# Two-block hybrid model in one kernel: first norm's squares on ScalarE, and another order of weight cuts, gate rows and delta-rule operations

### What is the reference?

```python
mod = c_act @ w_ada + b_ada                       # 48 columns of 128 per layer
shift1, scale1, gate1, shift2, scale2, gate2 = jnp.split(mod, 6, axis=-1)
h = modulate(rms_norm(x, norm1_g), shift1, scale1)
... = jnp.split(h @ w_in, split_points, axis=-1)  # rq, rk, rv, ...
...
# gated delta rule, per chunk of 64 tokens and head
lmat = jnp.where(strict, jnp.einsum('nbhid,nbhjd->nbhij', kb, k) * decay, 0.0)
amat = lmat + jnp.eye(CHUNK, dtype=f32)
u = lax.linalg.triangular_solve(amat, v * beta[..., None], ...)
w = lax.linalg.triangular_solve(amat, kb * jnp.exp(gc)[..., None], ...)
attn = jnp.einsum('nbhid,nbhjd->nbhij', q, k) * decay
```

### Which lines change?

It does the following, all in the order of instructions and in the engine that does them.

- The squares of the first norm are taken by ScalarE with an accumulated sum, where VectorE took its statistics; the two roots stand after the sixth and the eighth of VectorE's first sixteen modulations. The first four groups of weights are rounded and cut between the features.
- In the two first mixers, weights are rounded and cut ahead of the waits of the decay chain, and the splitting of the forgetting rows moves to the start of the forgetting attention.
- The gate rows of the down product stand after its first step, and ScalarE rounds weights ahead of them.
- In the delta rule, the product for the inverse (`c_u`) stands ahead of that for the scores (`c_att`), both tiles' first inverses stand ahead of their second levels' masks (`c_um`), and ScalarE copies the selection matrix.

```diff
--- before.py
+++ after.py
@@ -968,9 +968,9 @@
                     else:
                         block(u, (S, "conv", l, n))
                         block(g, (V, "val", "up", l, n))
-                    if n == 9:
+                for i, _ in enumerate(row_steps(f"down{l}", g_pair, KF, lambda k: V["g", "up", l, k // 2])):
+                    if i == 0:
                         gate_rows(f"down{l}")
-                rows_product(f"down{l}", g_pair, KF, lambda k: V["g", "up", l, k // 2])
                 site(f"down{l}")
 
             def block(at, freed):
@@ -1113,6 +1113,7 @@
                             pe.wait_ge(*S["c_conv", "cv", h0 + 2])
                             four(("c_vt", c), turn_of(lambda j: cc.v[:, h0 + j, v.tk]), S, "c_vt", c)
                             pe.wait_ge(*V["c_parts"])
+                            pe.wait_ge(*S["c_sel"])
                             four(("c_kb", c), lambda j, o: rows_of(o, h0 + j, 0, v.tk), V, "c_kb", c)
 
                             def diff(j, o):
@@ -1123,9 +1124,9 @@
                         for t in range(TT):
                             c, v = (half, t), chains[half, t]
                             pe.wait_ge(*V["c_kb", c])
+                            four(("c_u", c), mm_of(lambda j: cc.k[:, h0 + j, v.tk], lambda j: v.kb[:, j, :]), V, "c_u", c)
                             four(("c_att", c), mm_of(lambda j: cc.k[:, h0 + j, v.tk], lambda j: cc.q[:, h0 + j, v.tk]),
                                  V, "c_att", c)
-                            four(("c_u", c), mm_of(lambda j: cc.k[:, h0 + j, v.tk], lambda j: v.kb[:, j, :]), V, "c_u", c)
                             yield
                     else:
                         for t in range(TT):
@@ -1380,14 +1381,17 @@
                 pair = pair_of[sec]
                 if sec in eps_of:
                     for t in range(TT):
-                        act.wait_ge(*V["spread", sec, t])
+                        if sec != "start":
+                            act.wait_ge(*V["spread", sec, t])
                         go(norm.std[t], norm.square[t] if sec not in LN_SITES else norm.mean_var[t][:, 1:2], ACT.Sqrt,
-                           "std", sec, t, bias=eps_of[sec])
+                           "std", sec, t, bias=eps_of[sec], scale=1.0 / D if sec == "start" else 1.0)
                         act.wait_ge(*V["root", sec, t])
                         for n in range(2):
                             go(norm.y0[:, t, n * 512:(n + 1) * 512], x_tok[:, t, n * 512:(n + 1) * 512], ACT.Identity,
                                "y0", sec, t, n, bias=norm.shift[t] if sec in LN_SITES else 0.0, scale=norm.root[t])
                     for k in range(KD):
+                        if sec == "start" and k in (0, 2, 4):
+                            round_weights(1 + k // 2)
                         act.wait_ge(*V["y32", sec, k])
                         go(pair[0][:, k, :], norm.y32[:, k % 2, :], ACT.Copy, "h_hi", sec, k)
                         if between is not None and k % 2:
@@ -1459,6 +1463,7 @@
                 log_sigmoid(t3, la)
                 go(t3, t3, ACT.Ln, "gla_ln", l, bias=one_col)
                 yield
+                round_weights(limit(end_of[f"rk{l}", 2]))
                 for j in range(2):
                     act.wait_ge(*V["gla_d", l, j])
                     c4 = one.t_a[:, 512 + j * T:512 + (j + 1) * T].rearrange("p (n i) -> p n i", n=4)
@@ -1562,6 +1567,7 @@
                     round_weights(limit(end_of[g]))
                     act.wait_ge(*V["val", "up", l, n])
                     go(g_hi[:, 2 * n:2 * n + 2, :], ffn.cval[n % 2], ACT.Copy, "hi", "up", l, n)
+                round_weights(limit(group_at(f"down{l}", 0)))
                 gate_rows(f"down{l}")
                 site(f"down{l}", KF)
 
@@ -1687,6 +1693,8 @@
                     yield
                     act.wait_ge(*M["c_cols"])
                     go(cc.cols, whole("c_cols")[:, 0:48].rearrange("p (a w) -> p a w", a=TT), ACT.Copy, "c_cols")
+                    act.wait_ge(s_tab, TABLES["c"])
+                    go(cc.sel[0:40, :, :], heads_of(CC("sel_c"), 8)[0:40, :, :], ACT.Copy, "c_sel")
                     yield
 
                 def front(half, part_of):
@@ -1791,9 +1799,12 @@
 
             act.wait_ge(s_c, 16)
             act.activation(c_row, c_row, ACT.Silu).then_inc(*S("c_act"))
+            act.wait_ge(s_x, 16)
+            for t in range(TT):
+                act.wait_ge(*S.newest())
+                act.activation(norm.y0[:, t, :], x_tok[:, t, :], ACT.Square, accum_out=norm.square[t]).then_inc(*S("square", t))
             act.wait_ge(*V["consts"])
             act.wait_ge(s_in, 32)
-            act.wait_ge(s_x, 16)
             for at in range(n_stages):
                 if at == 0:
                     site("start", 0)
@@ -1867,15 +1878,18 @@
             def cut_weights(upto):
 
                 while cut[0] < len(loads) and group_of.get(cut[0], -1) <= upto:
-                    s = cut[0]
-                    if s in ada_of:
-                        modulate(s, *ada_of[s])
-                    else:
-                        n = group_of[s]
-                        dve.wait_ge(*HI[n])
-                        dve.tensor_tensor(cut_lo[slot_of[n]], raw[s % RAW_SLOTS][:, :, :],
-                                          cut_hi[slot_of[n]].bitcast(F32), ALU.subtract).then_inc(*LO(n))
-                    cut[0] += 1
+                    take_load()
+
+            def take_load():
+                s = cut[0]
+                if s in ada_of:
+                    modulate(s, *ada_of[s])
+                else:
+                    n = group_of[s]
+                    dve.wait_ge(*HI[n])
+                    dve.tensor_tensor(cut_lo[slot_of[n]], raw[s % RAW_SLOTS][:, :, :],
+                                      cut_hi[slot_of[n]].bitcast(F32), ALU.subtract).then_inc(*LO(n))
+                cut[0] += 1
 
             def modulate(s, l, m):
 
@@ -1999,6 +2013,8 @@
                         V.also("h", sec, k - 1)
                     return
                 for k in range(KD + 1):
+                    if sec == "start" and k in (3, 5, 7):
+                        cut_weights(k // 2)
                     if k < KD:
                         dve.wait_ge(*M["turned", sec, 1, k // 2])
                         ts(norm.y32[:, k % 2, :], halves(("turn", sec, k // 2))[:, k % 2, :], gain_of[sec][:, k:k + 1],
@@ -2069,6 +2085,7 @@
                 scan(cum, ones, lf)
                 ts(ncum, cum, -1.0, ALU.mult)
                 yield
+                cut_weights(limit(end_of[f"rk{l}", 2]))
                 log_sigmoid(la, la, t3, t2, "gla_ln", l)
                 ts(la, la, 1.0 / 16.0, ALU.mult)
                 for j in range(2):
@@ -2079,9 +2096,6 @@
                        ALU.subtract, "gla_d", l, j)
                 dve.wait_ge(s_tab, TABLES[f"one{l}"])
                 ts(one.sel[0:36, :, :], heads_of(C1("sel"))[0:36, :, :], 1.0, ALU.mult)
-                for parts, rows in ((one.rows_parts, cum), (one.rows2_parts, ncum)):
-                    two_rows(parts[0:36, :], one.c_parts[0:4, 3 * T:4 * T], one.c_parts[0:4, 4 * T:5 * T], rows,
-                             "fox_cum", l)
                 yield
 
             def retention(l):
@@ -2127,6 +2141,9 @@
                 yield from gated("gla", l, lambda h: vcol(f"gla_g{l}"), one.gg, 4)
 
             def fox(l):
+                for parts, rows in ((one.rows_parts, one.rows), (one.rows2_parts, one.rows2)):
+                    two_rows(parts[0:36, :], one.c_parts[0:4, 4 * T:5 * T], one.c_parts[0:4, 5 * T:6 * T], rows[0:4, :],
+                             "fox_cum", l)
                 yield
                 yield
                 norm_inverse(("fq", l))
@@ -2372,7 +2389,6 @@
                     yield
                     dve.wait_ge(s_tab, TABLES["c"])
                     dve.wait_ge(*S["c_cols"])
-                    ts(cc.sel[0:40, :, :], heads_of(CC("sel_c"), 8)[0:40, :, :], 1.0, ALU.mult)
                     two_rows(cc.parts[0:40, :, :], cc.hi_parts[0:8, 0:4, :], cc.hi_parts[0:8, 4:8, :], cc.rows[0:8, :, :],
                              "c_parts")
                     tt(cc.egb, cc.egc[1], cc.bec[1], ALU.mult)
@@ -2407,11 +2423,14 @@
                         for t in range(TT):
                             c, v = (half, t), chains[half, t]
                             dve.wait_ge(*S["c_dexp", c])
-                            tt(v.att, four("c_att", c), v.dec, ALU.mult, "c_att", c)
                             tt(v.U, four("c_u", c), v.dec, ALU.mult, "c_u", c)
                             tt(v.um0, v.U, bc(cc.levels[:, 0, :], 4), ALU.mult)
                             tt(v.Xt, bc(B("ident"), 4), v.um0, ALU.subtract, "c_xt", c, 0)
-                            tt(v.um, v.U, bc(cc.levels[:, 1, :], 4), ALU.mult, "c_um", c, 1)
+                            tt(v.att, four("c_att", c), v.dec, ALU.mult, "c_att", c)
+                            if t == TT - 1:
```

(12 more changed lines are left out.)

### What does the profiler show before the change?

One profiled execution on the slowest core, in us unless ns is written; L12 is line 12 of the kernel. 1 busy time (PEld: TensorE's weight loads), 2 busy tenths in 40 slices (PEclk: granted clock), 3 DMA queues, 4 the chain that ended last, 5 costly groups with the idle time before them and its releaser, 6 DMA issues.

```text
span 2334.7 us, 37283 instructions
## 1 busy us (share of the span) xinstructions
PE 2189.7 (94%) x15122; PEld 2014.1 (86%) x15122; DVE 1533.3 (66%) x2046; ACT 1151.7 (49%) x1514; POOL 11.0 (0%) x24
## 2 busy tenths in 40 slices
PE   1899999989899999999999899999999899989998
PEld 1788999987788999988997889977997798869986
DVE  6767687775767677765555786546554875567545
ACT  2545544553545555654443755435443754445443
POOL 0000000000000000000000000000000000000000
PEclk9999999999999999999999999999999999989998
DMA  7556755764556654555554356544554321126550
GB/s 276 216 190 220 241 197 182 232 225 139 202 190 220 236 194 164 193 189 193 184 166 151 121 180 237 186 139 177 194 189 145 119 91 55 55 91 230 187 189 31
DMA packets 109915, 409.30 MB, mean 175 GB/s; under 512 B 12305, under 2 KB 12305, under 8 KB 108209
## 3 DMA queue, kind: packets, MB, share of 16 engines
q1 hardware_dynamic: 107568, 392.22, 49.3%
q0 software_dynamic: 2176, 14.71, 1.7%
HBM read 405.83 MB, written 1.05 MB: 174 GB/s over the span
## 4 chain that ended last, share of the span: by engine, by line
PE 76%; DVE 14%; ACT 5%; issue 3%; DMA 1%; DVEq 0%; SPq 0%; ACTq 0%
PE psum L635 16%; PE psum L636 16%; PE psum L637 16%; PE psum L714 5%; PE psum L715 5%; PE psum L716 5%; DVE cut_lo L1876 2%; DVE work L1820 2%; ACT work L1285 2%; DVE work L1831 2%; DVE work L1827 1%; DMA raw<-in_stream 1%; PE psum L1079 1%; ACT cut_hi L1294 1%; DVE x_tok L1820 1%
## 5 line engine op out<-in xcount | busy, mean ns | idle before, releaser
L1876 DVE TENSOR_TENSOR cut_lo<-raw,cut_hi 128x1024 fp32r<-128x1024 f32 x649 | 780.0, 1223 | 473.1 <-ACT cut_hi L1294 472.1
L635 PE MATMUL psum<-h_hi,cut_hi 128*128 128x256 f32 x3328 | 958.9, 288 | 24.4 <-DVE cut_lo L1876 17.5
L636 PE MATMUL psum<-h_lo,cut_hi 128*128 128x256 f32 x3328 | 948.9, 285 | 0.0
L637 PE MATMUL psum<-h_hi,cut_lo 128*128 128x256 f32 x3328 | 947.8, 285 | 0.0
L1294 ACT ACTIVATE cut_hi<-raw 128x1024 fp32r<-128x1024 f32 x649 | 665.6, 1053 | 479.3 <-PE psum L637 250.8
L635 PEld LDWEIGHTS psum<-h_hi,cut_hi 128*128 128x128 f32 x3328 | 645.2, 194 | 34.4 <-issue 20.0
L636 PEld LDWEIGHTS psum<-h_lo,cut_hi 128*128 128x128 f32 x3328 | 645.1, 194 | 1.0 <-issue 1.0
L637 PEld LDWEIGHTS psum<-h_hi,cut_lo 128*128 128x128 f32 x3328 | 644.3, 194 | 0.0
L714 PE MATMUL psum<-cut_hi,g_hi 128*128 128x512 f32 x656 | 259.4, 395 | 4.6 <-DVE cut_lo L1876 3.0
L715 PE MATMUL psum<-cut_lo,g_hi 128*128 128x512 f32 x656 | 258.0, 393 | 0.0
L716 PE MATMUL psum<-cut_hi,g_lo 128*128 128x512 f32 x656 | 257.9, 393 | 0.0
(11 more groups left out here) (174 smaller groups left out, 1878.8 us busy)
## 6 DMA issues: line engine op xcount, KB each, us to landing
raw<-in_stream SPq DMA_DIRECT2D x745, 512.0 KB, 4.3
work<-in_ln_rows POOLq DMA_DIRECT2D x6, 1024.0 KB, 5.2
work<-in_tab POOLq DMA_DIRECT2D x2, 1664.0 KB, 7.2
work<-in_tabc POOLq DMA_DIRECT2D x1, 1088.0 KB, 6.5
x_tok<-in_x POOLq DMA_DIRECT2D x1, 1024.0 KB, 10.2
work<-in_taba POOLq DMA_DIRECT2D x1, 1024.0 KB, 5.0
out<-x_tok SPq DMA_DIRECT2D x1, 1024.0 KB, 3.9
work<-in_c_row SPq DMA_DIRECT2D x1, 512.0 KB, 3.9
```

The source lines that it names most:

```text
L635: pe.matmul(out, hi, pair[0][:, k, :], start=first, stop=False)
L636: pe.matmul(out, hi, pair[1][:, k, :], start=False, stop=False)
L637: third = pe.matmul(out, lo, pair[0][:, k, :], start=False, stop=last)
L1876: dve.tensor_tensor(cut_lo[slot_of[n]], raw[s % RAW_SLOTS][:, :, :], cut_hi[slot_of[n]].bitcast(F32), ALU.subtract).then_inc(*LO(n))
```

### What were the times without the change?

| what | value |
|---|---|
| time, median of 3 runs (lowest to highest) | 2331.94 us (2325.91 to 2338.24) |
| the profiled execution: its own time | 2336.48 us |
| its span in the trace | 2334.7 us |
| TensorE products busy | 2189.7 us, 94% of the span |
| VectorE busy | 1533.3 us, 66% |
| ScalarE busy | 1151.7 us, 49% |
| weight remainders on VectorE (`cut_lo`) | 649, mean 1223 ns |
| weight roundings on ScalarE (`cut_hi`) | 649, mean 1053 ns |
| VectorE products of 128x512 in `work` | mean 711 ns |
| TensorE's granted clock | 0.974 of full speed |

### What was predicted before the run?

TensorE, busy 94% of the span, was taken to bound the kernel, gains coming from its idle stretches: 13.5 (start) + 8 (decays) + 2.5 (delta rule) + 0.5 (gate rows) = 24.5 us, so 2307 us, range 2294 to 2321.

### What happened to the run time?

Change in run time: -0.78%.

The changed kernel takes 2314.46 us (median of 5 runs, 2311.22 to 2317.48) against 2334.93 us of the kernel before (5 runs): the ratio is 0.9922, with a 95% interval from 0.9905 to 0.9939. That is 18 us less by the ratio, 20.5 by the medians; 24.5 were forecast. The profiled execution took 2314.18 us, its span is 2312.4.

A forecast was written before the change was run, and what follows sets the result against it.

The forecast's parts named there:

- The start: Before TensorE's first weight product: features begin at about 34.3 us, last ready at about 48.6, seven slices already multiplied; gain about 13.5 us.
- The decays: Two first mixers: cuts go ahead of the decay chain, rotation wait grows; 4 of 5.7 us gained per layer, 8 in all.
- way to a slower kernel: Feature and decay loops: roundings hold up chains behind, nothing won at start, rotation 5 us later per layer; about 2345, slower 0.03.
- The delta rule: Transposes of the first inverses: two of nine VectorE products leave the second tile's way, 1.4 us per half, say 2.5 together.
- The gate rows: Ahead of the down product: hardly any wait stands there, so moving them counts as 0 to 1 us.

### Why was the prediction right on the outcome and wrong in two terms?

The main cause of the faster kernel is the new start, with the delta rule behind it. By the ratios, the start's part alone took 7.5 us off (2324.73 us against 2332.95), the delta rule's part alone 3.3 (2329.86), the decays' part alone nothing (2331.86). The whole change took 18 (ratio 0.9922).

**The start, forecast 13.5 us.** The forecast for TensorE was nearly right: the features were to run from 34.3 to 48.6 us and ran from 33.84 to 48.3 (with two modulations among them, where one was counted), and the first mixer's decay product came at 61.3 instead of 74.2, 12.9 us earlier. What failed is the step from there to the end: that TensorE, when it is early, is followed by the other engines. The decay chain begins with ScalarE's copy of the small projection, and ScalarE takes its work in order. Ahead of the copy stood the rounding of a weight group whose load was late: it took 9.8 us where 4.2 is the median of the run. It had been issued 1.3 us after the mixer's table of 1664 KB, which leaves as soon as the features are done, and it landed at 59.8, after the table (56.3). Before, a load landed as late (59.5) and ScalarE stood still for it too, 6.05 us against 7.13, but TensorE was still busy with the first projection. So the chain on VectorE began 8.8 us earlier and not 12.9, and the centring products, some 50 us behind the decay product, came 8.2 earlier.

Leaving the rounding and the cut of that one weight group to the next stretch brought the copy from 60.75 to 53.99 us and the centring products from 114.4 to 109.9; that shows the standstill to have held the chain. The stretch from the decay product to the score products was 34.5 us before, 37.8 in the changed kernel and 34.1 with the rounding moved. The remaining 1.4 of the 4.7 us lost on the way is TensorE's clock in the products behind (15.3 us at a granted clock of 0.90 where it was 13.9 at 1.00). The time of the kernel with the rounding moved, 2312.96 against 2314.46, is too near to say how much reaches the end.

The Trainium skill ("DMA: Bandwidth & Descriptors", section "Queues, rings and completion order") says that each DMA engine takes turns between the queues it has work for, packet by packet. The trace fits that only from 54 us on, when the table's queue moved 56 packets and the weights' 68 in 2 us. From 52 to 54 us it was 50 packets against 3, and 98.7% of the engines' time went to the table, though two weight loads had been issued by 51.1 us, and one issued at 42.4 us took 3.3 us in all. Why the weights' packets began so late no run shows, and no run moved the table, so that the table delays the load rests on this trace alone.

**The decays, forecast 8 us.** The step that failed is that taking away a wait of 5.7 us for a weight cut is worth 4 us in each of two layers, because the wait for the rotation, which comes next, grows only a little. The rotation on VectorE was the later of the two ends already. The same cuts stand ahead of it wherever they are put; moved ahead of the chain, they make VectorE stand still 3.76 and 1.36 us for ScalarE's rounding, as its timeline in the changed kernel shows, where with the start alone it stood 2.36; the difference eats most of the some 3.5 us that the moved row splitting frees. The chain's subtraction came at 81.33 where it was 76.56 with the start alone, the rotation's first operation at 90.16 against 91.04: 0.9 us gained. The prediction had named this, roundings that hold up the chains behind them, as its way to a slower kernel; it took back what the part was to gain, and no more. (The 2345 us given for that way does not come out of its terms: twice 5 us on top of 2331.94 make 2342.)

```profile
77.38 1.23 DVE L1890 TENSOR_TENSOR cut_lo<-raw,cut_hi 128x1024 fp32r<-128x1024 f32 x1 [3.76 <-ACT cut_hi L1295]
...
81.33 0.69 DVE L1831 TENSOR_TENSOR work<-work 128x512 f32<-128x512 f32 x1
...
86.73 1.23 DVE L1890 TENSOR_TENSOR cut_lo<-raw,cut_hi 128x1024 fp32r<-128x1024 f32 x1 [1.36 <-ACT cut_hi L1295]
...
90.16 0.68 DVE L1842 SCALAR_TENSOR_TENSOR work<-psum,work 128x512 f32<-128x512 f32 x1
```

On TensorE the wait for the cut became waits for the rotation's operands: the two together were 8.5 us in the first layer before, and are 10.6 in the changed kernel, 10.4 in the changed kernel with the decays as before. That kernel took 2315.28 us against 2314.46, 2 us more by the ratios and not resolved.

**The delta rule, forecast 2.5 us.** The forecast was that VectorE products leave the way of the first inverses. With this part alone the kernel took 3.3 us less (0.7 to 5.8), and the transposes of the first inverses wait 6.1 us for VectorE instead of 9.2 (6.2 in the changed kernel), so mechanism and size agree with it.

**The gate rows, forecast 0 to 1 us.** With the gate rows of the down product back in their place the changed kernel took 2317.19 us; 2.7 more by the medians and not resolved, and in the traces the stretches with the gate rows are about as long without the move (281.8 us against 281.6 in the first layer, 469.3 against 470.9 in the second).

**The sum.** 24.5 forecast, 18 measured (14 to 22). The first two terms were together some 14 us too high; without that the forecast would have been 10.5. The parts measured alone or by leaving them out add to 7.5 + 0 + 3.3 + 2.7, 13.5. The 4.5 us from there to the whole are not more than the intervals leave (2.5 to 4 us either way for each part alone and for the whole, more for the gate rows); whether the parts help each other was not settled. That the total came out closer to the forecast than its terms is luck: two terms were too high, and what made up for part of it was not in the forecast.

**A fall of one trace against another is not all the change.** The two profiled executions differ by 22.3 us, of which 1.4 + 1.6 + 1.9, about 5, lie in three stretches where the change does not explain them: two are as short with the new start alone, which has nothing new there, and the third is no shorter with it. The third is the one from the second layer's centring products to the gate rows of its mixer's output (busy times, then the granted clock, DMA share, GB/s): in the changed kernel, and with the start alone. TensorE is busy from end to end in both.

```profile
636.50:827.70 191.20, 191.20 (x1411) 176.05 (x1410) 136.80 (x192) 102.02 (x139) 0.00 (x0) 1.00 0.60 208
```

```profile
638.20:832.30 194.10, 194.10 (x1410) 178.93 (x1409) 134.03 (x182) 102.15 (x139) 0.00 (x0) 0.98 0.61 205
```

The stretch is 191.2 us at a granted clock of 1.00, and 194.1 at 0.98; before it was 192.6 at 0.99. The same products run at the lower of TensorE's two clocks for a little while in one execution and not in the other.

### What carries over to other kernels?

When the engine that bounds a kernel is brought forward, look at what its next operands wait for on the engines that work in order: a load that was late and harmless behind a backlog becomes the bound. A wait taken from an engine is worth only the distance to the next one that ends at the same chain, so sum the engine's waits before and after, not the one that fell. And read a part's worth of a few us from its runs alone; two single traces differ by as much in stretches that are the same.

### What did the runs show of the hardware?

Six 512 KB loads issued within 8 us behind a 1664 KB table on another queue took 9.8 to 10.3 us each, where the median of the run is 4.2, and landed after the table; the DMA engines moved 398 GB/s in all from 55 to 60 us. From 52 to 54 us the table's queue had 98.7% of the engines' time. The spread between runs of one kernel goes with the clock granted to TensorE, though not with it alone: in the five runs of the changed kernel 2311.22 us went with a mean granted clock of 0.981 and 2317.48 with 0.977, but two runs with the new start alone, both at 0.974, took 2324.26 and 2328.87 us.
